# Moving the attention tasks of a head from odd slots to the next even slot

## The chip, the cores and the metric

The kernel runs on one core of a Trainium2 chip. The metric is device microseconds of one execution (us); lower is better. The engines are TensorE (PE, with its weight loads PEld), VectorE (DVE), ScalarE (ACT), GpSimd (POOL) and SyncE (SP, which issues most of the loads). Each takes its instructions in the order in which they are written, and they meet at semaphores.

## What is computed

One layer of a hybrid decoder on 512 prompt tokens and 8 sample tokens (T = 520 columns), all in fp32:

```
h = RMSNorm(x);  z = h @ W_in                      # 7 blocks q,k,v,r,f,i,g of 128 columns per head
group A, 8 heads: RMSNorm + rotary on q,k;  o_att = (softmax(q1 k1) - lam softmax(q2 k2)) v
        (prompt: causal, 4 blocks of 128 queries;  samples: 256 cached keys in 2 pages, plus the new one)
group B, 8 heads: HGRN2 recurrence, chunkwise, state 128x128; the samples update their own states
x += concat(o_att, o_rnn) @ W_out;  x += ConvFFN(RMSNorm(x));  x += sigmoid(RMSNorm(x) @ W_pg) * (p @ W_pp)
```

The change lies in the first part, the heads.

## The kernel before

**Dense slots.** A dense product is made in split precision: of each weight tile ACT makes a high part (`split`, L1294) and DVE the rest (`low`, L1825), and PE makes five matmuls for each 128 rows of depth (L1075 to L1079). The work of a head is cut into 28 slots (`HALVES`); in a slot PE makes 20 such matmuls, a quarter of one of the seven blocks of z. A chunk of weights serves two slots, so PE waits for a split at each even slot. DVE evacuates a finished block at every fourth slot (`evacuate`).

**Small tasks.** All else that PE has to do in a head (transposes, scores, recurrence) is a list of small fp32 tasks, some one to eighty matmuls each. Two tables, `ATTENTION` for head h and `RECURRENCE` for head h-1, say behind which slot each task stands. `tasks_of` joins them, the recurrence's tasks first in each slot:

```python
for s in range(HALVES):
    plan.append((RECURRENCE.get(s, []) if recurrence else []) + (ATTENTION.get(s, []) if attention else []))
```

The first head has attention only, then come seven heads with both, and a last step with the recurrence of head 7 alone. The tasks behind one slot are called a group here (group 16 stands behind slot 16). PE makes a slot's dense part and then its group. DVE and ACT walk through the same plan: at slot s they first do what is due for the dense product (evacuation, `split`, `low`), then the late parts of the scores of slot s-1, then their shares of the tasks of slot s in the order of the plan.

**Two buffers.** Each task writes one of two PSUM tiles, `M[0]` and `M[1]`, in turn, in the order of the plan (`Scratch.place`). Before a task, PE waits until the task two places ahead of it in the plan has been read out:

```python
b, v = scratch.task(name, it)
if not isinstance(v, int) or v >= 2:
    pe.wait_ge(free[b], v - 1)
```

**The tasks that matter here**, with their PE lines: `q_turn` (transpose of the samples' queries, L861), `v_nat` and `k_nat` (transposes, L861), `score0` to `score3` (L908: 128, 256, 384, 512 keys), `s_score` (samples' scores, L861 and L914), `w0` to `w3` (transposed weights, L861), `s_prob` (L861), `s_out` (L935), of the attention; `rnn`, `s_upd` (L980, update of the samples' states), `s_rnn` (L986), `s_rnn_turn` (L991), `ssq_r` (L869), of the recurrence. `s_upd` is read out by eight DVE instructions (L1976), `s_rnn` by one (`s_ro`, L1982). `ssq_r` is read out by ACT with a logarithm into `rr`, for which a table is loaded; an exponential with another table load follows. A score is read out by DVE (L1899, then `neg_max`, L1903), ACT takes its exponentials at once, and a late part one slot later makes the weights `wgt` (L1909 to L1917) that the transposes w0 to w3 wait for. The samples' queries go out to memory and back to all partitions (`q_all`): ACT issues it at slot 13, once the store of `q_turn`'s result has landed, and DVE's `page_scores` at slot 14 (L1998, L2003) waits for it. SP loads the pages of values once the scores with the pages of keys are done.

Of the kernel before, what the change touches and what calls it, by code (L numbers as in the profile page):

```python
# [112 lines left out]

ATTENTION = {
    6: ["ssq_q"], 10: ["ssq_k"],
    11: ["q_turn"], 14: ["v_nat"], 15: ["k_nat", "score0"],
    16: ["s_score"], 17: ["score1"], 18: ["w0"], 19: ["s_prob", "score2", "w1"],
    21: ["score3"], 22: ["w2"], 24: ["w3", "s_out"], 25: ["s_turn"],
}
RECURRENCE = {  # L120
    0: ["att_out"], 1: ["ssq_a"], 3: ["i_nat"], 7: ["kh_nat"], 9: ["upd"], 11: ["intra"], 14: ["rnn"], 16: ["s_upd"], 18: ["s_rnn"], 19: ["s_rnn_turn"], 20: ["ssq_r"],
# [2398 lines left out]
```

How the kernel before makes its waits and increments, by code:

```python
        def load(c, slot, w, k0, n, col):  # L575
            src = w[:, bass.ds(k0, n), bass.ds(col, P)]
            if not isinstance(c, int) or c >= 2:
                sp.wait_ge(w_hi_ready, c - 1)
                sp.wait_ge(w_lo_ready, c - 1)
            sp.dma_start(w_raw[:, slot, 0:n, :], src).then_inc(w_landed[slot], 16)
# [1 line left out]
        def load_gate(f, i):  # L583
            sp.wait_ge(w_lo_ready, prep(f - 1, (3, 6)[i]) + 1)
            sp.dma_start(raw_gate[i], w_gate[:, i * KC:(i + 1) * KC, f * P:(f + 1) * P]).then_inc(w_landed[i], 16)
# [1 line left out]
        def load_up(f, i):  # L588
            if f > 0:
                sp.wait_ge(w_lo_ready, prep(f - 1, (4, 5)[i]) + 1)
            sp.dma_start(raw_up[i], w_up[:, i * KC:(i + 1) * KC, f * P:(f + 1) * P]).then_inc(flag(f"up_in{i}"), 16)
# [12 lines left out]
        def u_load(n):  # L605
            if n >= U_RING:
                sp.wait_ge(flag("u_lo_done"), n - U_RING + 1)
            sp.wait_ge(flag("u_stored"), (n + 1) * 16)
            sp.dma_start(u_raw[:, n % U_RING, :], u_d[n]).then_inc(flag(f"u_in{n % U_RING}"), 16)
# [1 line left out]
        def setup():  # L612
# [25 lines left out]
            load(2, 0, w_in, 0, KC, BLOCK_AT["k"])  # L638
            load(3, 1, w_in, KC, KC, BLOCK_AT["k"])
            sp.wait_ge(flag("pages_in"), 16)
# [8 lines left out]
        def x_back(k):  # L649
            if k not in MIX_DIRECT:
                sp.wait_ge(flag("act_lo_ready"), KT + k + 1)
            sp.dma_start(xT[:, k, :], xt_d[k]).then_inc(flag(f"tile_in{k}"), 16)
# [180 lines left out]
        def split_ready(c):  # L834
            pe.wait_ge(w_lo_ready, c + 1)
```

## Time and profile before

| | us |
|---|---|
| median of 3 runs | 2706.56 (2706.12 to 2711.26) |
| the profiled execution | 2710.62 |
| its span from first to last instruction | 2708.8 |
| PE busy in it | 2655.9 (98%) |
| DVE, ACT busy | 1863.1 (69%), 1215.9 (45%) |

A run has 1.8 us around its span. PE's busy time has pipelined matmuls in it whose ends are modelled; where the text needs lengths of work, it takes the distance from one start to the next. "x20" in a row is a count of instructions; an fp32 matmul leaves two records.

### The profile page before, as it was taken

The page shows a single profiled execution, that of the slowest core. Times are in us where ns is not written, and L with a number is a line of the kernel's source. Part 1 is how long each engine was busy: PE and PEld are TensorE (multiplying, and loading weights), DVE is VectorE, ACT ScalarE, POOL GpSimd, SP SyncE. Part 2 cuts the span into 40 slices and gives each one's busy share as a digit, 9 for nine tenths or more (in the row PEclk, how much of TensorE's full clock was granted, in tenths as well). Part 3 has the DMA queues.
Part 4 walks back from the last instruction along what each step waited for, and adds up shares of the span by engine and source line. Part 5 has one row for each costly group of instructions (what it writes and reads, how often), then busy time and mean ns, then how long its engine had stood idle before and what let it go on. Part 6 is the DMA issues. An engine that isn't in the chain of part 4 may idle for free. (4 is left out here: it accounts for less than half of the span.)

```text
span 2708.8 us, 51637 instructions
## 1 busy us (share of the span) xinstructions
PE 2655.9 (98%) x20527; PEld 2506.9 (93%) x20527; DVE 1863.1 (69%) x3000; ACT 1215.9 (45%) x1731; POOL 0.8 (0%) x7
## 2 busy tenths in 40 slices
PE   7999999999999998999999999999989999999998
PEld 7889889898898997999999999999979999999998
DVE  5575675675676567888888888888756666676444
ACT  6446455455456245544444444444433333344222
POOL 0000000000000000000000000000000000000000
PEclk9999999999999999999999999999989999999999
DMA  6343443343446353344344344344453334333332
GB/s 224 110 138 103 119 134 109 115 136 109 118 130 197 100 151 95 107 126 121 108 122 125 109 121 121 111 118 120 147 161 115 120 106 124 106 92 91 110 108 82
DMA packets 566553, 328.79 MB, mean 121 GB/s; under 512 B 17960, under 2 KB 541090, under 8 KB 566346
## 3 DMA queue, kind: packets, MB, share of 16 engines
q1 hardware_dynamic: 531738, 296.19, 37.1%
q10 hardware_dynamic: 34624, 29.94, 3.4%
q8 instruction: 133, 2.18, 0.3%
q14 instruction: 58, 0.48, 0.1%
HBM read 288.60 MB, written 37.64 MB: 120 GB/s over the span
## 5 line engine op out<-in xcount | busy, mean ns | idle before, releaser
L1075 PE MATMUL product<-act,w_hi 128*128 128x512 f32 x1504 | 616.5, 410 | 6.3 <-DVE act L2104 4.4
L1825 DVE TENSOR_TENSOR w_lo<-w_raw,w_hi 128x1024 fp32r<-128x1024 f32 (+1 forms) x322 | 381.3, 1184 | 331.0 <-ACT w_hi L1294 330.5
L1294 ACT ACTIVATE w_hi<-w_raw 128x1024 fp32r<-128x1024 f32 (+1 forms) x322 | 330.5, 1026 | 576.1 <-PE product L1079 516.9
L1079 PE MATMUL product<-act,w_lo 128*128 128x264 f32 x1504 | 430.7, 286 | 0.0
L1076 PE MATMUL product<-act,w_hi 128*128 128x264 f32 x1504 | 427.1, 284 | 0.0
L1077 PE MATMUL product<-act,w_hi 128*128 128x264 f32 x1504 | 424.9, 283 | 0.0
L1078 PE MATMUL product<-act,w_lo 128*128 128x256 f32 x1504 | 423.1, 281 | 0.0
L1077 PEld LDWEIGHTS product<-act,w_hi 128*128 128x128 f32 x1504 | 283.4, 188 | 68.1
L1075 PEld LDWEIGHTS product<-act,w_hi 128*128 128x128 f32 x1504 | 285.6, 190 | 22.3 <-issue 19.9
L1076 PEld LDWEIGHTS product<-act,w_hi 128*128 128x128 f32 x1504 | 285.9, 190 | 0.9
L1079 PEld LDWEIGHTS product<-act,w_lo 128*128 128x128 f32 x1504 | 283.4, 188 | 0.0
L1078 PEld LDWEIGHTS product<-act,w_lo 128*128 128x128 f32 x1504 | 283.2, 188 | 0.0
L1075 PE MATMUL product<-x_sets,w_hi 128*128 128x512 f32 x608 | 243.3, 400 | 12.0 <-DVE x_sets L2161 10.9
L1165 PE MATMUL product<-x_sets,w_hi 128*128 128x260 f32 x704 | 200.3, 285 | 3.4 <-DVE x_sets L2147 3.4
L1165 PE MATMUL product<-x_sets,act 128*128 128x260 f32 x704 | 202.3, 287 | 0.0
L1166 PE MATMUL product<-x_sets,w_hi 128*128 128x260 f32 x704 | 200.3, 285 | 0.0
L1167 PE MATMUL product<-x_sets,w_lo 128*128 128x260 f32 x704 | 199.6, 284 | 0.0
L1165 PE MATMUL product<-act,w_hi 128*128 128x260 f32 x704 | 199.4, 283 | 0.0
L1167 PE MATMUL product<-act,w_lo 128*128 128x260 f32 x704 | 199.0, 283 | 0.0
L1166 PE MATMUL product<-x_sets,act 128*128 128x260 f32 x704 | 199.0, 283 | 0.0
L1166 PE MATMUL product<-act,w_hi 128*128 128x260 f32 x704 | 198.5, 282 | 0.0
L1167 PE MATMUL product<-x_sets,act 128*128 128x260 f32 x704 | 198.2, 282 | 0.0
(310 smaller groups left out, 6035.4 us busy)
## 6 DMA issues: line engine op xcount, KB each, us to landing
w_raw<-in_w_in SPq DMA_DIRECT2D x112, 512.0 KB, 3.8
w_more<-in_w_up SPq DMA_DIRECT2D x88, 512.0 KB, 4.6
w_raw<-in_w_gate SPq DMA_DIRECT2D x88, 512.0 KB, 4.4
w_raw<-in_w_down SPq DMA_DIRECT2D x64, 384.0 KB, 3.3
w_raw<-in_w_down SPq DMA_DIRECT2D x64, 320.0 KB, 3.1
w_raw<-in_w_out SPq DMA_DIRECT2D x32, 512.0 KB, 4.2
w_raw<-in_w_ple_gate SPq DMA_DIRECT2D x32, 384.0 KB, 3.3
u_scratch<-x_cols SPq DMA_DIRECT2D x44, 260.0 KB, 2.0
```

Of the source, the lines that this page charges most:

```text
L1075: pe.matmul(both, hi, x[:, k, 0:2 * TA], start=begin, stop=False)
L1076: pe.matmul(far, hi, x[:, k, 2 * TA:TA + T], start=begin, stop=False)
L1077: pe.matmul(far, hi, x[:, k, TA + T:2 * T], start=False, stop=False)
L1078: pe.matmul(near, lo, x[:, k, TA:2 * TA], start=False, stop=end)
L1079: mm = pe.matmul(far, lo, x[:, k, 2 * TA:TA + T], start=False, stop=end)
L1165: pe.matmul(bank, hi, x_hi, start=first and k == 0, stop=False, skip_group_check=not first)
L1166: pe.matmul(bank, hi, x_lo, start=False, stop=False, skip_group_check=not first)
L1167: mm = pe.matmul(bank, lo, x_hi, start=False, stop=k == KC - 1, skip_group_check=not first)
L1294: act.activation(w_hi[:, slot, 0:n, :], w_raw[:, slot, 0:n, :], ACT.Copy).then_inc(w_hi_ready, 1)
L1825: dve.tensor_tensor(flat(w_lo[:, slot, 0:n, :]), flat(w_raw[:, slot, 0:n, :]), flat(w_hi[:, slot, 0:n, :]).bitcast(F32), ALU.subtract).the ...
```

## The change

Every task of the attention that stands at an odd slot between 11 and 21 moves to the next even slot; `s_turn` at 25 stays, and so does the whole recurrence.

```diff
 ATTENTION = {
     6: ["ssq_q"], 10: ["ssq_k"],
-    11: ["q_turn"], 14: ["v_nat"], 15: ["k_nat", "score0"],
-    16: ["s_score"], 17: ["score1"], 18: ["w0"], 19: ["s_prob", "score2", "w1"],
-    21: ["score3"], 22: ["w2"], 24: ["w3", "s_out"], 25: ["s_turn"],
+    12: ["q_turn"], 14: ["v_nat"],
+    16: ["k_nat", "score0", "s_score"], 18: ["score1", "w0"], 20: ["s_prob", "score2", "w1"],
+    22: ["score3", "w2"], 24: ["w3", "s_out"], 25: ["s_turn"],
 }
 RECURRENCE = {
     0: ["att_out"], 1: ["ssq_a"], 3: ["i_nat"], 7: ["kh_nat"], 9: ["upd"], 11: ["intra"], 14: ["rnn"], 16: ["s_upd"], 18: ["s_rnn"], 19: ["s_rnn_turn"], 20: ["ssq_r"],
```

The plan of a head with both parts, from slot 11 on:

```
before  11 intra q_turn | 14 rnn v_nat | 15 k_nat score0 | 16 s_upd s_score | 17 score1 | 18 s_rnn w0
        19 s_rnn_turn s_prob score2 w1 | 20 ssq_r | 21 score3 | 22 w2 | 24 w3 s_out | 25 s_turn
after   11 intra | 12 q_turn | 14 rnn v_nat | 16 s_upd k_nat score0 s_score | 18 s_rnn score1 w0
        19 s_rnn_turn | 20 ssq_r s_prob score2 w1 | 22 score3 w2 | 24 w3 s_out | 25 s_turn
```

## Rows read from the trace of the kernel before

**Rows 1.** The page: busy time and share of the span of each engine.

```profile
PE 2655.9 (98%) x20527; PEld 2506.9 (93%) x20527; DVE 1863.1 (69%) x3000; ACT 1215.9 (45%) x1731; POOL 0.8 (0%) x7
```

**Rows 2.** Busy time by windows, summed over seven windows, one for each head with both parts.

```profile
sum 721.01, PE 715.72 PEld 641.98 DVE 464.94 ACT 373.19 POOL 0.00; mean PE 102.25 PEld 91.71 DVE 66.42 ACT 53.31 POOL 0.00
```

**Rows 3.** Waits of PE within these seven heads: us in total, times, longest.

```profile
PE scratch L991 <- DVE s_ro L1982: 5.0, 7, 0.7
```

**Rows 4.** Timeline of PE, third head, slots 15 to 24: start, us, instruction, count, [idle before].

```profile
283.38 0.48 PE L1075 MATMUL product<-act,w_hi 128*128 128x512 f32 x1
...
286.35 0.71 PE L861 MATMUL scratch<-const,z_k 128*128 128x128 f32 x5
286.99 0.49 PE L908 MATMUL scratch<-z_k,z_q 64*128 64x128 f32 x4
...
290.47 1.13 PE L980 MATMUL scratch<-s_iexp,ks_nat 4*128 4x512 f32 x4
291.53 0.44 PE L861 MATMUL scratch<-const,s_raw 128*128 128x128 f32 x2
...
295.12 0.70 PE L908 MATMUL scratch<-z_k,z_q 64*128 64x256 f32 x4
...
298.81 0.62 PE L986 MATMUL scratch<-s_state,z_r 128*1 128x128 f32 x16
299.36 0.33 PE L861 MATMUL scratch<-const,wgt 128*128 128x128 f32 x1
...
303.25 0.61 PE L991 MATMUL scratch<-tables,s_ro 128*128 128x4 f32 x4 [0.71 <-DVE s_ro L1982]
303.72 0.41 PE L861 MATMUL scratch<-const,s_p 128*128 128x128 f32 x2
...
304.17 0.92 PE L908 MATMUL scratch<-z_k,z_q 64*128 64x384 f32 x4
...
305.02 0.44 PE L861 MATMUL scratch<-const,wgt 128*128 128x128 f32 x2
...
308.18 1.04 PE L869 MATMUL scratch<-mix_r,const 128*128 128x260 f32 x4
...
312.01 1.13 PE L908 MATMUL scratch<-z_k,z_q 64*128 64x512 f32 x4
...
316.29 0.48 PE L1075 MATMUL product<-act,w_hi 128*128 128x512 f32 x1
...
322.10 0.61 PE L861 MATMUL scratch<-const,wgt 128*128 128x128 f32 x4
```

**Rows 5.** Timeline of DVE, same head.

```profile
282.17 2.35 DVE L1998 TENSOR_TENSOR k_pages<-k_pages,q_all 128x1024 f32<-128x1024 f32 x2
284.44 2.46 DVE L2003 TENSOR_REDUCE s_raw<-k_pages 128x8 f32<-128x512 f32 x4
...
292.91 2.15 DVE L1976 SCALAR_TENSOR_TENSOR s_state<-s_state,f_s,scratch 128x128 f32<-128x128 f32 x8
...
302.78 0.42 DVE L1982 TENSOR_SCALAR s_ro<-scratch 128x256 f32<-128x256 f32 x1
```

**Rows 6.** Timeline of ACT, same head.

```profile
265.28 1.28 ACT L1305 ACT_TABLE_LOAD   x1
268.78 0.70 ACT L1305 ACTIVATE rr<-scratch,const 128x520 f32<-128x520 f32 x1 [2.21 <-PE scratch L869]
...
275.60 0.33 ACTq L1476 DMA_DIRECT2D q_all<-q_scratch  x1
```

**Rows 7.** Timeline of PE behind two of its longer idle times, after the heads.

```profile
852.05 0.47 PE L1075 MATMUL product<-act,w_hi 128*128 128x512 f32 x1 [1.92 <-issue]
...
1962.80 0.47 PE L1075 MATMUL product<-x_sets,w_hi 128*128 128x512 f32 x1 [1.57 <-DVE x_sets L2161]
```

**Rows 8.** Windows behind the first of them: length, busy us (x started), then PEclk, DMA share, GB/s.

```profile
852.45:855.86 3.41, 3.41 (x16) 3.22 (x15) 3.41 (x10) 3.36 (x5) 0.00 (x0) 0.50 0.95 319
855.87:859.28 3.41, 3.41 (x25) 3.17 (x24) 2.18 (x5) 3.38 (x5) 0.00 (x0) 1.00 0.99 312
```

## Prediction

> **What bounds the kernel now.** The page comes first: PE is busy for 98% of the span, no other engine for more than 69% [rows 1]. So whatever PE does longer, or waits for, goes straight into the time; DVE and ACT count only where PE waits for them. The windows of the seven heads with both parts say the same of the stretch that changes: 721.01 us, PE busy in 715.72 of them, 103.0 us a head [rows 2]. Of the 5.3 us in which PE idles there, 5.0 are one wait, 0.7 us in each of the seven heads, of the task `s_rnn_turn` for DVE's `s_ro` [rows 3]. The heads repeat to within some hundredths, so one of them is enough; I take the third and read PE's timeline in it [rows 4], from start to start. From slot 15's first matmul at 283.38 to slot 23's at 316.29 are 32.91 us; outside that stretch only `q_turn` moves. From there I lay out the new order on PE, and on DVE and ACT [rows 5, 6] look up who releases each task.
>
> **The prices** [rows 4]. A single slot, with the turn to the next group, is 286.35 - 283.38 = 2.97 us; two slots in one piece are 322.10 - 316.29 = 5.81. A merged pair therefore saves only 2 x 2.97 - 5.81 = 0.13 us: the dense product loses little at a group, and "fewer groups" alone is worth little. The tasks, from start to start (the last of a group less its slot's 2.97): `k_nat` 0.64, `score0` 290.47 - 286.99 - 2.97 = 0.51, `s_upd` 1.06, `s_score` 295.12 - 291.53 - 2.97 = 0.62, of which I take 0.45, because that next start waited for `s_upd`'s reader, who ends at 292.91 + 2.15 = 295.06 [rows 5]; `score1` 0.72, `s_rnn` 0.55, `s_rnn_turn` 0.47, `s_prob` 0.45, `score2` 0.85, `w1` 308.18 - 305.02 - 2.97 = 0.19, `ssq_r` 0.86, `score3` with `w2` 316.29 - 312.01 - 2.97 = 1.31. For `w0` I take 0.1: it is a single transpose, and 303.25 - 299.36 - 2.97 = 0.92 is nearly all the wait of [rows 3].
>
> **What the change removes.** Slots 15 and 16, 17 and 18, 21 and 22 each become one piece (0.4 us together). The wait of `s_rnn_turn` goes: `s_ro` stands today behind the late part of `score1`, in the new order `s_rnn` is DVE's first task at slot 18, with a slot of cover before `s_rnn_turn`. Slots 19 and 20 keep a group each.
>
> **What it adds: two waits inside groups.** With two buffers the third task of a group needs the first one read out. Group 16 becomes `s_upd`, `k_nat`, `score0`, `s_score`. `score0` takes `s_upd`'s buffer. `s_upd` ends 1.13 us after its start; DVE starts some 0.06 later (the pause between DVE's end at 295.06 and `score1` at 295.12 is one such hand-over) and needs 2.15 us [rows 5]; with another 0.06 `score0` can start 3.40 us into the group. PE has work for 1.06 + 0.64 = 1.70. That is 1.70 us of waiting, and nothing covers it: today a dense slot lies between `s_upd` and the next user of its buffer, and even that one (`score1`, above) starts only when the reader is done. DVE must be free when `s_upd` ends: `page_scores` end at 284.44 + 2.46 = 286.90, then come an evacuation and a `low`, for which I allow 2.9 us (an estimate: together they touch 2,056 columns, as many as the 2.35 us of the two products of L1998 [rows 5], in four instructions instead of two), about 289.8, while group 16 starts at about 289.4 and `s_upd` ends at 290.5. So 0.7 us are left.
>
> Group 18 is `s_rnn`, `score1`, `w0`. `w0` takes `s_rnn`'s buffer: 0.62 + 0.06 + 0.42 + 0.06 = 1.16 us into the group, and PE works until 0.55 + 0.72 = 1.27. No wait.
>
> Group 20 is `ssq_r`, `s_prob`, `score2`, `w1`, and `score2` takes `ssq_r`'s buffer, which ACT's logarithm frees. ACT's rows show what that takes: the logarithm of an earlier sum of squares runs 0.70 us once PE is done, and its table load of 1.28 us ran ahead of that wait, right behind the split [rows 6]. So `score2` can start 1.04 + 0.04 + 0.70 + 0.06 = 1.84 us into the group, where PE has work until 0.86 + 0.45 = 1.31: 0.53 us of waiting. The end of ACT's load I put at 0.5 us ahead of `ssq_r`'s end, behind `score1`'s exponentials, the late part, `s_rnn_turn`'s square and the split of slot 20; without that cover each us late is a us of PE.
>
> A page speaks of these loads. The Trainium skill, "ScalarE: Activation LUTs", section "What ACT_TABLE_LOAD costs", gives 1.28 us for the load and 1.38 more for a drain at each change of tables. The load agrees with the row; the drain doesn't show in it. With the drain the logarithm would come some 0.9 us later in each head, 6 us in all.
>
> Group 22 is `score3`, `w2`; the weights of `score2` are ready some 3 us before. `w3` in group 24 keeps about 0.9 us to the weights of `score3`.
>
> **The sum.** After: three pairs of slots 17.43, two single slots 5.94; group 16: 3.40 + 0.51 + 0.45 = 4.36; group 18: 0.55 + 0.72 + 0.10 = 1.37; group 19: 0.47; group 20: 1.84 + 0.85 + 0.19 = 2.88; group 22: 1.31. Together 33.76, against 32.91: 0.85 us more. `q_turn` alone behind slot 12 breaks another piece of three slots; a broken pair costs 0.13, so I take 0.10. That is 0.95 us a head and 6.6 us in seven. In the first head there is neither `s_upd` nor `ssq_r`; `s_score` waits there for ACT's copies of `k_nat` instead, some 0.5 us against as much won by merging: nothing. `q_turn`'s later place delays the store, and `q_all` with it, by a slot, from 275.60 to about 278.6 [rows 6]; `page_scores` start at 282.17 today [rows 5], and landing in 3.5 us it is just in time. SP's queue keeps its order: the pages of values wait for `page_scores` as before.
>
> Bounds: if the four hand-overs of 0.06 cost nothing and `s_score` and `s_rnn_turn` are 0.15 shorter each than I take them, a head costs 0.4 us (3 in all); if DVE and ACT are each 0.5 us later than their cover allows, 1.95 (14 in all).
>
> **What an idle PE does to its clock.** The trace has no idle of 1.7 us in the heads, but two outside. Behind 1.92 us of idle the granted clock was at 0.50, its lower level of 1.2 GHz, for 3.41 us, in which PE started 16 matmuls instead of the 25 of the next such stretch [rows 7, 8]. Behind 1.57 us no such fall is in the trace. The new wait in group 16 lies between the two, and around it stand tasks that fill the array less than the dense product. Price of one fall: 9 matmuls x 2.97 / 20 = 1.3 us. I take it in three of the seven heads, 4.0 us; bounds are none (0) and all seven (9.4).
>
> **Forecast.** 6.6 + 4.0 = 10.6 us. Against the profiled execution's own 2710.62 that gives 2721.2; this execution lies 4.1 us above the median of the three runs, and it is that median that I add to: 2706.56 + 10.6 = 2717.2.
>
> **Rivals.**
> - The clock holds in all heads: 2706.56 + 6.6 = 2713.2. For it speaks that 1.57 us passed without a fall, against it that 1.92 did not.
> - The other side, faster: the two buffers come free early, because PE's `s_upd` and `ssq_r` signal sooner than their modelled ends, so that the two waits (2.2 us together) shrink; below 1.3 us a head the change pays, and with none it would give 0.95 - 2.23 = -1.3 us a head, 2697.6. Against it: `score1` starts 0.06 us behind the release even now [rows 4, 5], so the 2.15 us of DVE are fully in the path.
> - `q_all` lands late: each us beyond the 0.7 that DVE has left is a us in group 16. Two us late: 1.3 x 7 = 9 more without any fall of the clock, 2722. Against it: nothing waited for it so far.
> - The drain of the page: 2713.2 + 6 = 2719, or 2723 with the falls. Against it stands the row of the load.
> - The change doesn't do what it says: it does, but for little. A head goes from 19 groups to 17, since `intra` keeps slot 11 and `s_rnn_turn` slot 19.
>
> **How the numbers follow.** Chances: waits and falls of the clock 0.48; waits alone 0.34; faster 0.08; late `q_all` 0.07; the drain 0.03. A measurement of this kernel can tell about 0.2%, 5.4 us, from no change. The first case lies beyond that in nearly all of its chance (0.46); waits alone, 6.6 with bounds 3 to 14, in six tenths (0.20); late `q_all` and the drain wholly (0.10); that makes slower 0.76. Faster by more than 5.4 us takes most of its case, 0.06; 0.18 is left within. The range leaves out most of the faster case (0.08) below and about 0.08 above: from 2708, which is waits alone at the low bound, to 2725, which is all seven falls with the waits a third larger than I take them. For the likeliest case alone 2711 to 2724.
>
> **What would show it.** In the profile after, PE's waits should list L908 on DVE's `s_state` seven times with about 1.7 us, L908 on ACT's `rr` seven times with about 0.5, and no more L991 on `s_ro`. Group 16 should take 4.2 to 4.5 us, group 20 about 2.9, a head 104 us and, where the clock falls, 105.3. The granted clock should show some stretches at 0.50 right behind group 16. I am wrong if the wait behind `s_upd` is under 1.2 us, if DVE is still at `page_scores` when `s_upd` ends, or if ACT reaches the logarithm more than 0.5 us late.

## The result and the profile after

The kernel after takes 2727.52 us (median of 4 runs, 2722.99 to 2728.11), the kernel before, run beside it, 2708.63 (4 runs, 2706.12 to 2711.26): the ratio is 1.0065, with a 95% interval of 1.0053 to 1.0077. It is slower, as forecast, and by more than forecast: the time lies above the range. The profiled execution is one of 2728.11 us with a span of 2726.2, 17.4 us more than that of before.

On the page PE is still busy for 98% of the span, but 7.4 us longer, with the same number of instructions [rows 1]:

```profile
PE 2663.3 (98%) x20527; PEld 2514.9 (92%) x20527; DVE 1866.4 (68%) x3000; ACT 1216.9 (45%) x1731; POOL 0.8 (0%) x7
```

So there are two things to look for: PE idles more, and what it does takes longer. The waits of PE in the seven joint heads give the first (us in total, times, longest):

```profile
PE scratch L908 <- DVE s_state L1976: 11.0, 7, 1.6
PE scratch L908 <- ACT rr L1305: 3.2, 7, 0.5
```

The 5.0 us of `s_rnn_turn` [rows 3] are gone; the two new waits stand where they were expected and make 14.2. The windows show the second (length, busy us and instructions started of PE, PEld, DVE, ACT, POOL, then PEclk, DMA share, GB/s). The first row is all that comes ahead of the joint heads, then come the heads, three windows in the third head, all that comes behind the heads, and the sum over the heads:

```profile
0.00:129.14 129.14, 113.08 (x761) 102.78 (x762) 71.78 (x160) 65.83 (x106) 0.83 (x7) 0.97 0.55 171
...
129.14:236.03 106.89, 104.87 (x820) 94.22 (x819) 66.85 (x142) 53.31 (x87) 0.00 (x0) 0.97 0.40 115
236.03:339.94 103.91, 101.89 (x820) 91.58 (x819) 66.77 (x142) 53.16 (x87) 0.00 (x0) 1.00 0.41 118
339.94:445.48 105.54, 103.52 (x821) 93.07 (x819) 66.85 (x142) 53.29 (x87) 0.00 (x0) 0.98 0.40 116
445.48:550.95 105.47, 103.45 (x821) 92.97 (x820) 66.76 (x142) 53.27 (x87) 0.00 (x0) 0.98 0.40 117
...
400.14:403.55 3.41, 1.84 (x14) 0.87 (x11) 2.83 (x9) 0.74 (x2) 0.00 (x0) 1.00 0.52 144
403.55:406.96 3.41, 3.41 (x15) 3.22 (x16) 2.39 (x14) 1.33 (x6) 0.00 (x0) 0.50 1.10 325
406.96:410.37 3.41, 3.41 (x25) 3.17 (x25) 0.99 (x3) 1.46 (x2) 0.00 (x0) 1.00 1.11 326
...
867.36:2726.20 1858.84, 1826.21 (x14042) 1761.19 (x14040) 1326.16 (x1844) 776.35 (x1014) 0.00 (x0) 0.99 0.40 118
...
sum 738.22, PE 724.06 PEld 650.89 DVE 468.44 ACT 374.70 POOL 0.00; mean PE 103.44 PEld 92.98 DVE 66.92 ACT 53.53 POOL 0.00
```

Only the second joint head keeps a granted clock of 1.00; it takes 103.91 us. Five heads take 105.45 to 105.54 at 0.98. In each of them the clock falls to 0.50, that is 1.2 GHz, for 3.41 us right behind group 16 (the window 403.55:406.96), where PE starts 15 matmuls instead of the 25 of the next window. The first joint head takes 106.89, with a fall of 6.83 us from 191.93. The heads sum to 738.22, against 721.01 [rows 2].

That splits the 17.2 us of the heads: without falls seven heads would take 7 x 103.91 = 727.4, which is 6.4 over before, for order and waits; the rest, 738.2 - 727.4 = 10.8, is the clock. A fall of 3.41 us costs 105.47 - 103.91 = 1.56, the long one 106.89 - 103.91 = 2.98. Ahead of the joint heads another 2.4 us are lost (129.14, 126.73 before), behind them 2.2 fewer are spent (1858.84, 1861.06 before): 2.4 + 17.2 - 2.2 = 17.4.

The 2.2 behind the heads come from the clock too. The kernel before has two falls of 3.41 us there which the kernel after doesn't have: the one of [rows 7, 8], and one behind an idle of 2.30 us (PE's timeline, then a window, both of before):

```profile
1079.72 0.39 PE L1165 MATMUL product<-act 128*128 128x260 f32 x1 [2.30 <-DVE x_cols L2309]
```

```profile
1081.15:1084.56 3.41, 3.41 (x18) 3.41 (x17) 2.42 (x4) 1.25 (x2) 0.00 (x0) 0.50 0.49 140
```

In the kernel after PE idles in the same two places for 1.87 and 2.33 us, and the clock stays at 1.00:

```profile
871.63 0.47 PE L1075 MATMUL product<-act,w_hi 128*128 128x512 f32 x1 [1.87 <-issue]
...
1097.74 0.39 PE L1165 MATMUL product<-act 128*128 128x260 f32 x1 [2.33 <-DVE x_cols L2309]
```

```profile
872.03:875.44 3.41, 3.41 (x26) 3.23 (x25) 3.41 (x10) 3.36 (x5) 0.00 (x0) 1.00 1.00 326
1099.17:1102.58 3.41, 3.41 (x31) 3.41 (x30) 2.45 (x4) 1.28 (x2) 0.00 (x0) 1.00 0.49 141
```

By the starts of the same matmuls in both traces, the first missing fall wins 1.5 us and the second 1.3; some 0.6 are lost again elsewhere. So about the same idle, in the same place, is followed by a fall in one execution and by none in another.

PE's timeline shows groups 16 and 20 of the joint head without a fall, and ahead of them the end of group 20 of the first head (columns as in [rows 4]):

```profile
102.61 0.92 PE L908 MATMUL scratch<-z_k,z_q 64*128 64x384 f32 x4
104.81 0.44 PE L861 MATMUL scratch<-const,wgt 128*128 128x128 f32 x2 [1.29 <-DVE new_v L1938]
...
295.73 1.13 PE L980 MATMUL scratch<-s_iexp,ks_nat 4*128 4x512 f32 x4
296.79 0.76 PE L861 MATMUL scratch<-const,z_k 128*128 128x128 f32 x5
299.11 0.49 PE L908 MATMUL scratch<-z_k,z_q 64*128 64x128 f32 x4 [1.56 <-DVE s_state L1976]
...
299.95 0.47 PE L1075 MATMUL product<-act,w_hi 128*128 128x512 f32 x1
...
305.85 0.62 PE L986 MATMUL scratch<-s_state,z_r 128*1 128x128 f32 x16
...
313.37 1.04 PE L869 MATMUL scratch<-mix_r,const 128*128 128x260 f32 x4
...
315.19 0.92 PE L908 MATMUL scratch<-z_k,z_q 64*128 64x384 f32 x4 [0.46 <-ACT rr L1305]
...
316.23 0.48 PE L1075 MATMUL product<-act,w_hi 128*128 128x512 f32 x1
```

`score0` starts 299.11 - 295.73 = 3.38 us into group 16 and `score2` 1.82 into group 20. In the first head, which has no recurrence, `w1` waits 1.29 us. DVE's timeline shows who is late in both places:

```profile
103.17 1.22 DVE L1825 TENSOR_TENSOR w_lo<-w_raw,w_hi 128x1024 fp32r<-128x1024 f32 x1
104.31 0.25 DVE L1935 TENSOR_REDUCE w_sum<-scratch 128x8 f32<-128x16 f32 x2
104.48 0.28 DVE L1938 COPY new_v<-scratch 128x128 f32<-128x128 f32 x1
...
289.26 2.36 DVE L1998 TENSOR_TENSOR k_pages<-k_pages,q_all 128x1024 f32<-128x1024 f32 x2 [0.70 <-DMA q_all<-q_scratch]
...
295.38 1.22 DVE L1825 TENSOR_TENSOR w_lo<-w_raw,w_hi 128x1024 fp32r<-128x1024 f32 x1
296.90 2.15 DVE L1976 SCALAR_TENSOR_TENSOR s_state<-s_state,f_s,scratch 128x128 f32<-128x128 f32 x8 [0.30 <-PE scratch L980]
```

The readers of the first head's `s_prob` and new value (L1935, L1938) stand behind the `low` of slot 20, and `w1` needs the buffer that L1938 frees. In the joint head `q_all` lands 0.70 us later than DVE would take it, and yet DVE is there 0.30 us before `s_upd` ends.

### The profile page after: what moved, and what is told of

Same layout as the page of the kernel before. It is cut to its first block and busy times, and to the rows that moved or that the text cites. A ratio compares the mean times of both kernels' runs of the same rounds, so it can differ in the third digit from the quotient of the medians.

```text
span 2726.2 us, 51637 instructions
## 1 busy us (share of the span) xinstructions
PE 2663.3 (98%) x20527; PEld 2514.9 (92%) x20527; DVE 1866.4 (68%) x3000; ACT 1216.9 (45%) x1731; POOL 0.8 (0%) x7
```

## The experiments

Each ratio is to the kernel before on the same chip, and each trace is of one execution. The diffs show only the entries of the tables that move; the rest of a line is left out. Of group 16 the account so far is an argument: the idle of 1.56 us comes first, the clock falls right behind it.

**Group 16 alone.** Only `k_nat` and `score0` move, all else stays as before:

```diff
-    14: ["v_nat"], 15: ["k_nat", "score0"],
-    16: ["s_score"],
+    14: ["v_nat"],
+    16: ["k_nat", "score0", "s_score"],
```

> Only k_nat and score0 move, from slot 15 to 16; all else stands as before the change. Theory (the wait for the reader of s_upd in group 16, and the falls of the clock behind it, are most of the loss): the wait of score0 for s_state is there in all seven heads with 1.6 us; the old wait of s_rnn_turn (0.7) shrinks, since PE arrives later; a head without a fall takes about 103.6 us (103.0 before the change, 103.9 with the whole change); falls of the clock in four to seven heads at 1.5 us each; in all +10 to +15 us, ratio 1.004 to 1.0055. Rival (the falls come from the later, larger groups 18 to 22): no fall in the heads, +4 us, ratio 1.0015.

2721.51 us, ratio 1.0049 (1.0033 to 1.0066). PE's waits in the heads:

```profile
PE scratch L908 <- DVE s_state L1976: 10.9, 7, 1.6
```

The heads take 103.50 and 103.52 (two) and 105.03 to 105.06 (five): the falls come with the move of two tasks. A head without one is only 0.5 us over 103.0, mostly because `s_rnn_turn`'s wait of 0.7 goes here too. So group 16 is the place, for the waits and for the clock.

**All but group 16.** The change, with `k_nat` and `score0` left at 15:

```diff
-    16: ["k_nat", "score0", "s_score"], 18: ["score1", "w0"], 20: ["s_prob", "score2", "w1"],
+    15: ["k_nat", "score0"], 16: ["s_score"], 18: ["score1", "w0"], 20: ["s_prob", "score2", "w1"],
```

> The whole change but for k_nat and score0, which stay at slot 15. Theory: no wait for s_state and no fall of the clock in the heads; the wait of s_rnn_turn stays away, the 0.5 us for the logarithm of ssq_r stays; a head takes about 102.4 us, 0.6 less than before the change; with some 1.3 us of waiting for new_v in the first head, in all -3 us, ratio 0.9985 to 0.9995. Rival (later and larger groups cost by themselves, or bring the falls): 103.5 us a head or more, falls of the clock, ratio 1.002 or more.

2705.34 us, ratio 0.9985 (0.9976 to 0.9995). The second wait is all that is left, and the clock never falls in the heads (waits of PE, then the window of one head):

```profile
PE scratch L908 <- ACT rr L1305: 3.2, 7, 0.5
```

```profile
127.67:230.06 102.39, 101.93 (x821) 91.68 (x819) 66.69 (x142) 53.27 (x87) 0.00 (x0) 1.00 0.41 120
```

The other moves win 0.6 us a head even with the wait of 0.5 for the logarithm. The two parts (+0.5 and -0.6) don't add up to +0.91, since both win the 0.7 of `s_rnn_turn`, which can be won once; that leaves 0.3 a head. Some of it is the wait of `score1` for `s_upd`'s reader, for which the prediction took 0.17 in the kernel before and which neither part has; the rest stays open.

**The wait filled with full matmuls.** The change, with three fp32 matmuls of 128 rows and 256 columns in the task `k_nat`, whose result nobody reads:

```diff
+        if name == "k_nat" and r is not None:
+            for _ in range(3):
+                pe.matmul(M[b][:, 1, P:3 * P], ident, const[:, 0:2 * P], start=True, stop=True)
```

> The whole change, and in group 16 of the seven heads PE makes three more fp32 matmuls of 256 columns within k_nat, 1.3 us of work whose result nobody reads, where it otherwise waits for s_state. Theory (the falls come from the idle time): no fall of the clock in the heads; the wait for s_state shrinks to 0.4 us, while a head still takes 103.9 to 104.1 us; in all +7 to +9 us, ratio 1.0025 to 1.0035. Rival (they come from the small tasks, which fill the array little, idle or not): falls in five heads or more, ratio 1.006 or more.

2718.07 us, ratio 1.0036 (1.0022 to 1.0050): more work on PE, and 9.5 us less than the kernel after. In the profiled execution (2715.82 us) all seven heads take 104.06 us, none with a fall; the slowest of the other four (2721.05) has a mean clock of 0.991 against 0.995, so falls in its heads can't be excluded. PE's timeline in group 16:

```profile
187.72 1.13 PE L983 MATMUL scratch<-s_iexp,ks_nat 4*128 4x512 f32 x4
...
189.27 1.46 PE L902 MATMUL scratch<-const 128*128 128x256 f32 x6
...
191.15 0.49 PE L911 MATMUL scratch<-z_k,z_q 64*128 64x128 f32 x4 [0.31 <-DVE s_state L1979]
```

`score0` still comes 191.15 - 187.72 = 3.43 us into the group, so the dependency is what it was. What the fill gives back is the clock alone. Whether the idle or the rows do it, this run can't tell: the fill takes most of the idle away, and it puts work of 128 rows in its place.

**The wait filled with narrow matmuls.** The same three, with 4 rows instead of 128:

```diff
-                pe.matmul(M[b][:, 1, P:3 * P], ident, const[:, 0:2 * P], start=True, stop=True)
+                pe.matmul(M[b][:, 1, P:3 * P], ident[0:4, :], const[0:4, 0:2 * P], start=True, stop=True)
```

> As the kernel with the filled wait, but the three added matmuls in group 16 have 4 rows instead of 128, whose result nobody reads; they take as long and leave as much idle time, some 0.3 us. Theory A (the clock falls for idle time alone): no fall in the heads, as with the full matmuls, 104.1 us a head, ratio 1.003 to 1.0035. Theory B (matmuls with few rows count for little): falls in three heads or more, 105.6 us where one comes, ratio 1.005 or more.

2731.33 us, ratio 1.0083 (1.0067 to 1.0098), the slowest of all. PE's timeline and then windows:

```profile
187.91 1.13 PE L983 MATMUL scratch<-s_iexp,ks_nat 4*128 4x512 f32 x4
...
189.56 1.56 PE L902 MATMUL scratch<-const 4*128 4x256 f32 x6
...
191.30 0.49 PE L911 MATMUL scratch<-z_k,z_q 64*128 64x128 f32 x4
192.15 0.44 PE L861 MATMUL scratch<-const,s_raw 128*128 128x128 f32 x2 [0.36 <-ACT k_nat L1343]
```

```profile
190.02:193.43 3.41, 3.05 (x21) 2.22 (x20) 2.48 (x13) 1.15 (x5) 0.00 (x0) 1.00 0.86 244
193.43:196.84 3.41, 3.41 (x15) 3.12 (x15) 1.49 (x7) 1.32 (x6) 0.00 (x0) 0.50 0.99 277
```

By the trace PE is busy where it idled before: 3.05 of 3.41 us ahead of the fall, where the kernel after had 1.84, and `score0` waits no more. Yet the clock falls, now in all seven heads (105.87 to 105.91 us each). The two fills differ in the rows they use; the idle in the group is nearly the same, 0.36 us in front of `s_score` here and 0.31 in front of `score0` with 128 rows. So in these runs PE kept its clock when it was busy with many rows and lost it when it was as busy with few. The `s_upd` in front of the wait is such work itself (4 rows, 1.13 us). The seven heads of one execution are not seven trials, since the fall begins at nearly the same place in each, 5.52 us behind `s_upd`'s start in the first and 5.06 in the last. But the totals repeat it: the four executions with 4 rows took 2729.94 to 2732.84 us, the five with 128 rows 2715.61 to 2721.05.

**Another order in group 16.** The change, with the attention's tasks ahead of `s_upd` in this group, so that the reader of `s_upd` has a dense slot to run in:

```diff
+    parts = [RECURRENCE.get(s, []) if recurrence else [], ATTENTION.get(s, []) if attention else []]
+    plan.append(parts[1] + parts[0] if s == 16 else parts[0] + parts[1])
```

> The whole change, but behind slot 16 the attention's tasks come ahead of the recurrence's: k_nat, score0, s_score, s_upd. Groups are as large and as many as with the whole change. Theory (the order over the two buffers costs, not the size of the group): no wait for s_state; s_score waits about 0.4 us for ACT's copies of k_nat; a head takes about 102.8 us, no fall of the clock; in all 0 to +2 us, ratio 1.000 to 1.001. Rival (a group of four tasks is too long without dense work): falls of the clock, a head of 103.5 us or more, ratio 1.003 or more.

2711.52 us, ratio 1.0009 (0.9999 to 1.0018). The wait for `s_state` is gone and most of the loss with it: five heads take 102.93 to 103.37. But two take 104.25, which I did not expect: the clock falls at 500.1, with only 0.41 us of idle in the group (PE's timeline, then windows):

```profile
497.16 0.49 PE L909 MATMUL scratch<-z_k,z_q 64*128 64x128 f32 x4
498.07 0.44 PE L862 MATMUL scratch<-const,s_raw 128*128 128x128 f32 x2 [0.41 <-ACT k_nat L1341]
...
498.55 1.13 PE L981 MATMUL scratch<-s_iexp,ks_nat 4*128 4x512 f32 x4
```

```profile
496.68:500.09 3.41, 3.00 (x21) 1.77 (x19) 1.94 (x9) 1.90 (x8) 0.00 (x0) 1.00 0.47 120
500.09:503.50 3.41, 3.41 (x16) 3.22 (x15) 3.06 (x14) 0.18 (x2) 0.00 (x0) 0.51 1.00 291
```

With that the account "idle of more than about 1.6 us, then a fall" is refuted. It is what led to the narrow fill.

**That idle covered.** The order above with one 128-row matmul ahead of `score0`:

```diff
+    if i == 0 and r is not None:
+        pe.matmul(M[b][:, 1, P:3 * P], ident, const[:, 0:2 * P], start=True, stop=True)
```

> As the kernel with the reader last in group 16 (k_nat, score0, s_score, s_upd), which showed two falls of the clock in the heads with only 0.4 us of idle in that group; here one more fp32 matmul of 256 columns, whose result nobody reads, stands ahead of score0 and fills most of that idle. Theory A (idle time alone lets the clock fall): no fall in the heads. Theory B (small tasks that use few rows or columns of the array count as little as idle time): one or more falls in the heads, behind group 16, though PE waits there for less than 0.1 us. A head without a fall takes about 103.0 us by either.

One execution, 2711.80 us, no fall in the heads and no wait for `k_nat`. It fits both readings, idle and rows, for the fill takes the idle away and adds full rows; with two falls of seven in the run before it, none in one execution decides nothing.

**`ssq_r` one slot later.** All but group 16, with `ssq_r` in slot 21, so that `score2` needn't wait for the logarithm:

```diff
-    20: ["ssq_r"],
+    21: ["ssq_r"],
```

> As all but 16, and ssq_r moves from slot 20 to 21, so that score2 no longer takes its buffer. Theory: the wait of score2 for the logarithm (0.5 us a head) goes, one more group costs 0.2; a head takes 102.1 to 102.4 us; in all -4 to -7 us against before, ratio 0.9975 to 0.9985. Rival (ACT becomes late: logarithm, exponential and two table loads now stand ahead of the split of slot 22 and of score3): PE waits for wgt of score3 in group 24 or for a split, a head of 102.5 us or more, ratio 0.999 or more.

2708.55 us, ratio 0.9993 (0.9984 to 1.0002); the heads take 102.70, 0.3 more than with `ssq_r` at 20. That is the rival of the expectation. The wait moved, to `w3` (PE's waits):

```profile
PE scratch L861 <- DVE wgt L1917: 4.8, 7, 0.7
```

**`q_turn` alone.** The kernel before with this one task at 12:

```diff
-    11: ["q_turn"],
+    12: ["q_turn"],
```

> Only q_turn moves, from slot 11 to 12. Theory: a head grows by 0.1 to 0.2 us for the broken piece of three slots, the later q_all delays page_scores by some tenths of a us that nobody waits for; +1 us in all, ratio 0.9995 to 1.001. Rival (the later q_all holds up DVE and with it score0 and s_score): a head grows by 0.5 us or more and PE waits for score or s_raw, ratio 1.0015 or more.

2710.08 us, ratio 1.0002 (0.9992 to 1.0011). The total can't tell it from no change; the heads can: 103.09 to 103.13, some 0.1 more than 103.0, for which 0.10 was taken.

**Two versions with `q_turn` back at 11.** The first is the run with `ssq_r` at 21, with that one task back:

```diff
-    12: ["q_turn"],
+    11: ["q_turn"],
```

> As e5, with q_turn back at slot 11: a head 0.1 us shorter than there, 102.0 to 102.3 us; in all -5 to -8 us, ratio 0.997 to 0.998. Rival (ACT late, as for e5): ratio 0.999 or more.

2706.40 us, ratio 0.9987 (0.9978 to 0.9996), heads of 102.57; `wgt` is waited for as above, and it falls short of what was expected. The second has `ssq_r` at 20 as it was, so that only the tasks of slots 17, 19 and 21 move (edit to the kernel before):

```diff
-    17: ["score1"], 18: ["w0"], 19: ["s_prob", "score2", "w1"],
-    21: ["score3"], 22: ["w2"],
+    18: ["score1", "w0"], 20: ["s_prob", "score2", "w1"],
+    22: ["score3", "w2"],
```

> As all but 16, with q_turn back at slot 11 as well: what is left of the change are the moves of slots 17, 19 and 21. Theory: 0.1 us a head less than there, 102.3 us a head, no fall of the clock in the heads; ratio 0.9975 to 0.999. Rival (the place of q_turn is covered elsewhere and gives nothing back): a head of 102.4 us, ratio as all but 16, 0.9985.

2703.18 us, ratio 0.9977 (0.9968 to 0.9986): the fastest, ahead of both kernels. One head:

```profile
127.60:229.86 102.26, 101.80 (x820) 91.57 (x819) 66.67 (x142) 53.32 (x87) 0.00 (x0) 1.00 0.42 120
```

103.0 - 102.26 = 0.74 us in each of seven heads are 5.2 of the 6.4 us won against 2709.54, the median of the kernel before on that chip.

## Why the forecast was right in direction and short in size

**The two waits: right.** `score0` started 3.38 us into group 16 (3.40 forecast) and idled 1.56 (1.70); DVE's reader began 296.90 - 295.73 = 1.17 into the group and took its 2.15. `score2` started 1.82 into group 20 (1.84) and idled 0.46 (0.53). A head without a fall takes 103.91, the forecast's 103.0 + 0.95 almost to the hundredth: 6.4 us in seven heads where 6.6 were taken. That it comes so close is in part luck: the two waits are 0.21 us shorter together than forecast, and two slots in one piece take 305.85 - 299.95 = 5.90 us here, not 5.81. The rival in which the buffers come free early is out.

**The falls of the clock: the step that failed.** "I take it in three of the seven heads, 4.0 us": the mechanism was named, the place was right (right behind group 16), the term was mis-sized. It measured 10.8 us, more than the forecast's bound for all seven heads (9.4): falls in six heads, of which one lasted twice as long, at 1.56 instead of 1.3. The price was low because it came from the matmuls that start in a fall behind the heads, 16 for 25; here it is 15 for 25, and 10 x 2.97 / 20 = 1.5. The count, three instead of six, was low for another reason. It was read off two idle times, 1.57 us without and 1.92 with a fall [rows 7], as if the length of the idle decided. It doesn't: the kernel after has idles of 1.87 and 2.33 us behind the heads without a fall, and falls behind 1.56 in group 16. Both idles of [rows 7] end in the dense product, while this wait has a `s_upd` of 4 rows in front and a `score0` of 64 behind, and the two fills show that the rows count: 128 rows, no fall in the seven heads profiled; 4 rows, seven falls. The forecast saw "tasks that fill the array less" and gave them no weight of their own.

The Trainium skill, "TensorE: Matmul & The Clock Gate", section "A second HAM failure mode: psum-queue depth-cycling", tells of a kernel in which PE idles for moments between groups of matmuls that go around PSUM's banks, and the clock swings between its two levels. The kernel after does that, 1.56 us at a time; the narrow fill shows the swing with no such idle in front of `score0` and only 0.36 us behind it.

Why the second joint head had no fall, and five heads of seven with group 16 alone, I can't say; the same wait of 1.56 us is in each. What does change from head to head in the kernel after is where the fall begins: 3.1 us behind `s_upd`'s start in the first, 3.9 in the third, 5.2 in the seventh.

**The first head: wrong.** It was taken as nothing. `s_score`'s wait for `k_nat` was foreseen (0.5, the trace has 0.4); that `w1` would wait 1.29 us for the reader of the new value, behind an evacuation and a `low` that slot 19 doesn't have, was not. These two are 1.7 of the 2.4 us. The other 0.7 come in the first product, where the change moves nothing: PE starts it 0.1 us later than before (32.27, 32.14 before), but a fall of 6.83 us that both traces have there begins at 31.50 and not at 29.84, so more of the product lies in it, and at its end PE is 0.8 us behind.

**`q_all`: just in time, and no more.** It came 0.70 us late for DVE, and DVE still had 0.30 left before `s_upd` ended. The rival was that close.

**The table load: no drain.** ACT's timeline in group 20:

```profile
312.41 1.28 ACT L1305 ACT_TABLE_LOAD   x1
314.44 0.69 ACT L1305 ACTIVATE rr<-scratch,const 128x520 f32<-128x520 f32 x1 [0.75 <-PE scratch L869]
```

The load was over 0.75 us before PE was, and the logarithm followed PE at once. The load's 1.28 us are those that the Trainium skill, "ScalarE: Activation LUTs", section "What ACT_TABLE_LOAD costs", gives; a drain that would delay the logarithm isn't there.

**The base.** The forecast added 10.6 to 2706.56. With more runs the kernel before had a median of 2708.63, so 2 of the 10.3 us between 2717.2 and 2727.52 are the base; 6.8 are the falls (10.8 - 4.0) and 2.4 the first head. Less 0.2 at the waits and the 2.2 behind the heads, two falls fewer in a place where the change moves nothing, that leaves 8.8; the remaining 1.5 are the difference between the medians (18.9) and the two profiled spans (17.4).

## What to carry to other kernels

A group of small tasks over two buffers costs a wait wherever its third task comes before the first one's reader is done: lay out the reader's time against the work between them before merging groups, or put the task with the long reader last, where the dense work covers it (that took 16 us off here). In a kernel that PE bounds, look behind each new wait at the granted clock: here the clock cost 10.8 us, more than the waits that led to it, and heads with and without a fall have to be told apart before their lengths are compared. Fewer groups are worth little in themselves: a merged pair was priced at 0.13 us, and by the piece of 5.90 it is worth 2 x 2.97 - 5.90 = 0.04, against 0.7 for the wait that went away.

## What the runs showed that was not expected

Work that keeps PE busy in the trace need not hold its clock. With three fp32 matmuls of 256 columns in the wait it stayed at 1.00 in all seven heads profiled when they had 128 rows (2718.07 us), and it fell in all seven when they had 4 (2731.33), though PE was busy for 3.05 of the 3.41 us ahead of the first fall. With the reader last it fell in two heads of seven behind 0.41 us of idle, with PE busy for 3.00 of 3.41 us ahead of one. And an idle of 2.3 us in the dense products behind the heads was followed by a fall in one trace and by none in another.
